# A hybrid decoder step on eight cores: value blocks requested later, sample products in one job, a third key and value buffer, gates ahead of key turns

## The diff under test

- The buffers `kvo` and the semaphores `kv_out` are three instead of two; ACT waits for the stores of the row three before.
- In tiles 4 to 7 the section of the gates (3) stands right behind q on PE, ahead of the turn and the rows, and its silu on ACT ahead of the copies.
- ACT asks for the value block of tile `tt - 3` at the end of tile `tt` (3 to 6), and for those of tiles 4 to 7 after jobs 1, 3, 5 and 7.
- The samples' steps are moved: on PE q from job 4 to 8 and the weighing from 16 to 20; on DVE all three products from jobs 4, 5 and 6 to job 8, the spreading from 9 to 12, the end from 16 to 20; on ACT the exponentials from 8 to 10; on POOL and SP ones and windows from 8 to 10.
- POOL issues `load_a(0)` after row 7 of pair 0 instead of after row 15.

```diff
@@ -317,7 +317,7 @@
     here = A.off
-    b.kvo = [A.alloc("kvo", [256], F32) for _ in range(2)]
+    b.kvo = [A.alloc("kvo", [256], F32) for _ in range(3)]
     b.kb = A.alloc("krows", [4, 128], BF16)
@@ -347,7 +347,7 @@
     b.y_out = [sem("b_y_out0"), sem("b_y_out1")]
-    b.kv_out = [sem("b_kv_out0"), sem("b_kv_out1")]
+    b.kv_out = [sem("b_kv_out%d" % i) for i in range(3)]
     b.kc_in = sem("b_kc_in")
@@ -718,9 +718,9 @@
         return [tt for tt, sec in PIECES[j] if sec == s]
-    TAIL_B = {4: 1, 16: 2, 34: 3}
-    TAIL_B_ACT = {8: 1, 34: 3}
-    TAIL_B_DVE = {4: 0, 5: 1, 6: 2, 9: 3, 16: 4}
+    TAIL_B = {8: (1,), 20: (2,), 34: (3,)}
+    TAIL_B_ACT = {10: (1,), 34: (3,)}
+    TAIL_B_DVE = {8: (0, 1, 2), 12: (3,), 20: (4,)}
     TAIL_A = {42: 1}
@@ -730,8 +730,8 @@
 
-        e.wait_ge(*b.kv_out[0].at(g * 16 + 14))
-        e.wait_ge(*b.kv_out[1].at(g * 16 + 15))
+        for x in range(g * 16 + 13, g * 16 + 16):
+            e.wait_ge(*b.kv_out[x % 3].at(x))
         e.wait_ge(*b.pool.at(("k", g * 16 + 15)))
@@ -796,18 +796,19 @@
             e.wait_ge(*b.act.at(("kvo", x)))
-            e.tensor_copy(out=b.V[:, 16 + t16, :], in_=b.kvo[x % 2][:, 128:256]).then_inc(*b.pool.up(("v", x)))
+            e.tensor_copy(out=b.V[:, 16 + t16, :], in_=b.kvo[x % 3][:, 128:256]).then_inc(*b.pool.up(("v", x)))
             if g and t16 == 0:
...
                 e.wait_ge(*b.ktp.at((x - 4) // 4))
-            e.tensor_copy(out=b.kb[:, t16 % 4, :], in_=b.kvo[x % 2][:, 0:128]).then_inc(*b.pool.up(("k", x)))
+            e.tensor_copy(out=b.kb[:, t16 % 4, :], in_=b.kvo[x % 3][:, 0:128]).then_inc(*b.pool.up(("k", x)))
 
...
             rows(0, t16)
-        e.wait_ge(*n.dve.at(("xn", 31)))
-        load_a(0)
+            if t16 == 7:
+                e.wait_ge(*n.dve.at(("xn", 31)))
+                load_a(0)
         start_done(e)
@@ -816,7 +817,7 @@
             for j in range(NJ):
-                if j == 8:
+                if j == 10:
                     e.wait_ge(*b.t_dve.at(("prod", g, 2)))
@@ -960,14 +961,16 @@
                     values(g, tt)
-                else:
+                    if g == 0:
+                        turn_x(e, tt + 1)
+                section(g, "b", PP, 3, tt, b.pe, (b.act.at(("gb", g, tt)),))
+                if tt >= 4:
                     if tt > 4:
...
                         rows(g, t16)
-                if g == 0 and tt + 1 < NT:
-                    turn_x(e, tt + 1)
-                section(g, "b", PP, 3, tt, b.pe, (b.act.at(("gb", g, tt)),))
+                    if g == 0 and tt + 1 < NT:
+                        turn_x(e, tt + 1)
                 if g and tt == 1:
@@ -1006,8 +1009,8 @@
                     section_a(g, tt, 3)
-                if j in TAIL_B:
-                    tail_b(g, TAIL_B[j])
+                for seg in TAIL_B.get(j, ()):
+                    tail_b(g, seg)
             tail_a(g, 0)
@@ -1085,22 +1088,24 @@
                 e.activation(out=by_residue(b.qz[0][0:64, tt // 4 * WB:(tt // 4 + 1) * WB], tt), in_=by_token(bk(("b", g, tt, 0))[0:64, :]), func=AF.Copy, scale=cst["qscale"][0:64, g:g + 1]).then_inc(*b.act.up(("q", g, tt)))
+                if g == 0 and tt < 4:
+                    shift_act(e, tt + 1)
+                e.wait_ge(*b.pe.at((g, tt, 3)))
+                if g:
+                    e.wait_ge(*b.fin.at((g - 1, tt)))
+                e.activation(out=b.gbs[:, tk], in_=bk(("b", g, tt, 3))[:, :], func=AF.Silu).then_inc(*b.act.up(("gb", g, tt)))
                 if tt >= 4:
...
                             conv_done(e, g - 1)
-                        if x >= 2:
-                            e.wait_ge(*b.kv_out[x % 2].at(x - 2))
-                            e.wait_ge(*b.pool.at(("k", x - 2)))
-                        e.activation(out=b.kvo[x % 2], in_=bk(("b", "kv", x))[:, 0:256], func=AF.Copy).then_inc(*b.act.up(("kvo", x)))
-                if g == 0 and tt + 1 < NT:
-                    shift_act(e, tt + 1)
-                e.wait_ge(*b.pe.at((g, tt, 3)))
-                if g:
-                    e.wait_ge(*b.fin.at((g - 1, tt)))
-                e.activation(out=b.gbs[:, tk], in_=bk(("b", g, tt, 3))[:, :], func=AF.Silu).then_inc(*b.act.up(("gb", g, tt)))
+                        if x >= 3:
+                            e.wait_ge(*b.kv_out[x % 3].at(x - 3))
+                            e.wait_ge(*b.pool.at(("k", x - 3)))
+                        e.activation(out=b.kvo[x % 3], in_=bk(("b", "kv", x))[:, 0:256], func=AF.Copy).then_inc(*b.act.up(("kvo", x)))
+                    if g == 0 and tt + 1 < NT:
+                        shift_act(e, tt + 1)
                 if g and tt == 1:
@@ -1108,12 +1113,10 @@
                         squares_act(e, tt + 2)
-                if tt >= 2:
-                    values_in(g, tt - 2)
+                if 3 <= tt < 7:
+                    values_in(g, tt - 3)
             if g == 0:
                 start_done(e)
-            values_in(g, 6)
-            values_in(g, 7)
             tail_b(g, 0)
@@ -1127,6 +1130,8 @@
                     e.activation(out=a.cgs, in_=bk(("a", g, tt, 1))[:, :], func=AF.Copy).then_inc(*a.act.up(("cg", u)))
+                if j in (1, 3, 5, 7):
+                    values_in(g, 4 + j // 2)
                 if j == 25:
@@ -1137,8 +1142,8 @@
                         silu(g, tt)
-                if j in TAIL_B_ACT:
-                    tail_b(g, TAIL_B_ACT[j])
+                for seg in TAIL_B_ACT.get(j, ()):
+                    tail_b(g, seg)
             inverse(g, 7, NJ - 1)
@@ -1329,8 +1334,8 @@
                     normed(g, tile_done(j - 2))
-                if j in TAIL_B_DVE:
-                    tail_b(g, TAIL_B_DVE[j])
+                for seg in TAIL_B_DVE.get(j, ()):
+                    tail_b(g, seg)
             normed(g, 7)
@@ -1404,9 +1409,9 @@
                     rows = slice(t16 * 128, (t16 + 1) * 128)
-                    e.dma_start(out=O["k_p"][rows, gc], in_=b.kvo[x % 2][:, 0:128]).then_inc(*b.kv_out[x % 2].up(None, 16))
+                    e.dma_start(out=O["k_p"][rows, gc], in_=b.kvo[x % 3][:, 0:128]).then_inc(*b.kv_out[x % 3].up(None, 16))
                     for hh in range(2):
-                        e.dma_start(out=O["v_p"][rows, g * 128 + hh * 64:g * 128 + (hh + 1) * 64], in_=b.kvo[x % 2][:, 192 - hh * 64:256 - hh * 64]).then_inc(*b.kv_out[x % 2].up(x, 16))
+                        e.dma_start(out=O["v_p"][rows, g * 128 + hh * 64:g * 128 + (hh + 1) * 64], in_=b.kvo[x % 3][:, 192 - hh * 64:256 - hh * 64]).then_inc(*b.kv_out[x % 3].up(x, 16))
                 values_out(g, tt)
@@ -1426,7 +1431,7 @@
         last_out(7)
-        stage_end(e, b.kv_out[0].at(), b.kv_out[1].at(), b.y_out[0].at(), b.y_out[1].at(), b.ks_out.at(), b.kc_in.at(), b.vc_in.at(),
+        stage_end(e, b.kv_out[0].at(), b.kv_out[1].at(), b.kv_out[2].at(), b.y_out[0].at(), b.y_out[1].at(), b.ks_out.at(), b.kc_in.at(), b.vc_in.at(),
                   b.v_out[0].at(), b.v_out[1].at(), b.v_in[0].at(), b.v_in[1].at(), b.v_in[2].at(), a.y_out[0].at(), a.y_out[1].at(), a.cp_out.at(), a.cs_out.at(), a.par_in.at())
```

## The program it belongs to

```python
h = rmsnorm(x, g) * (1 + scale) + shift
z = h @ w_in
bg, cg, xv, ga, q, k, v, gb = split_cols(z, [W_A, W_A, W_A, W_A, W_B, W_B, W_B, W_B])
y_a, conv_new = short_conv(bg, cg, xv, cw, cb, conv_prev)     # B * conv3(C * x)
y_a = y_a * jax.nn.silu(ga)
# prompt: windows (128, 1), (512, 4), (2048, 16), ALiBi, 16 heads of 64, merged by denominators
o = dilated_attn_prompt(q, k, v, slopes)
k_new, v_new = k[:, L - keep:], v[:, L - keep:]               # last 2048 rows are outputs
# samples: the same windows over a cached k and v
o = dilated_attn_decode(q, k, v, buf_k, buf_v, slopes)
y_b = o.reshape(Bn, L, W_B) * jax.nn.silu(gb)
out = jnp.concatenate([y_a, y_b], axis=-1) @ w_out
```

## Where the time went without the edit

| | us |
|---|---|
| median of the runs shown (2) | 3018.01 |
| lowest and highest run | 2923.14 and 3112.88 |
| the profiled execution | 2922.28 |
| its span, slowest core (core 4) | 2920.3 |
| spans of the eight cores | 2869.1 to 2920.3 |
| mean granted TensorE clock, core 4 | 0.953 |

### One profiled run, no edit

How to read it: one execution, slowest core, us unless ns; L and a number is a source line. 1 busy time by engine, 2 the same in 40 slices (tenths; PEclk the granted TensorE clock), 3 DMA queues, 4 the chain that set the end, 5 groups by cost and what they waited for, 6 DMA issues and landing times.

```text
span 2920.3 us, 56095 instructions; the slowest of 8 cores (2869.1 to 2920.3 us)
## 1 busy us (share of the span) xinstructions
PE 2557.9 (88%) x18245; PEld 1503.2 (51%) x18554; DVE 1180.4 (40%) x2067; ACT 1315.8 (45%) x2525; POOL 601.0 (21%) x743
## 2 busy tenths in 40 slices
PE   5976998998998988988979989599998999999778
PEld 2443665655655655655646656244444555555333
DVE  2422553543535525515525535234343234333323
ACT  1632643634634625535436446333345455545412
POOL 0002121221221221211211213211123011122423
PEclk9988999999999999999999999799999999999889
DMA  8756135044063082361451334642245312212464
GB/s 221 236 167 92 30 43 95 20 56 82 20 78 61 23 91 45 28 102 31 31 98 28 52 71 79 142 93 79 73 152 157 69 36 53 60 41 38 95 212 157
DMA packets 400357, 243.54 MB, mean 83 GB/s; under 512 B 267351, under 2 KB 372847, under 8 KB 396993
## 3 DMA queue, kind: packets, MB, share of 16 engines
q1 hardware_dynamic: 230252, 184.24, 21.2%
q0 software_dynamic: 101520, 38.67, 14.9%
q10 hardware_dynamic: 68307, 17.04, 2.8%
HBM read 205.92 MB, written 72.87 MB: 95 GB/s over the span
## 4 chain that ended last, share of the span: by engine, by line
PE 61%; DMA 13%; DVE 9%; issue 8%; ACT 5%; SPq 3%; POOL 1%; ACTq 0%; DVEq 0%; another core or an unknown queue 0%; POOLq 0%
PE bank L948 9%; PE bank L1566 8%; PE bank L933 5%; PE bank L916 4%; PE bank L911 4%; DMA VD<-Vones 4%; PE bank L1884 4%; PE bank L2457 4%; PE bank L1587 4%; DMA v_p<-kvo 4%; PE bank L1986 4%; PE bank L870 3%; PE bank L1894 2%; PE bank L510 2%; DMA Kc<-ck 2%
## 5 line engine op out<-in xcount | busy, mean ns | idle before, releaser
L1065 ACT ACTIVATE pT<-bank 128x512 bf16<-128x512 f32 (+1 forms) x768 | 381.1, 554 | 295.3 <-PE bank L916 293.0
L948 PE MATMUL bank<-hT,panelA 128*128 128x512 bf16 x1408 | 384.8, 393 | 41.3 <-DVE t L1281 33.3
L870 PE MATMUL bank<-hT,panelB 128*128 128x512 bf16 x1204 | 288.8, 390 | 31.5 <-ACT hT L575 19.8
L916 PE MATMUL bank<-qz,kT 128*128 128x128 bf16 x2752 | 284.7, 223 | 0.0
L916 PEld LDWEIGHTS bank<-qz,kT 128*128 128x128 bf16 x2752 | 246.2, 117 | 63.3
L793 POOL TENSOR_TENSOR ybt<-inv,gbs 128x512 bf16<-128x512 f32 x64 | 155.2, 2425 | 498.6 <-DVE inv L1256 498.6
L933 PEld LDWEIGHTS bank<-pT,Vones 128*128 128x128 bf16 x2752 | 187.2, 99 | 135.0 <-issue 57.6
L933 PE MATMUL bank<-pT,Vones 128*128 128x128 bf16 x2752 | 223.1, 221 | 26.6 <-ACT pT L1065 15.7
L1566 PE MATMUL bank<-hT,yt 128*128 128x512 bf16 x1003 | 227.2, 382 | 20.3 <-DMA yt<-Ysc 19.2
L1248 DVE TENSOR_TENSOR acc<-bank,acc 128x512 f32<-128x512 f32 x256 | 176.2, 689 | 125.2 <-PE bank L933 121.8
L911 PE MATMUL bank<-c_nd,ident_d 128*128 128x512 bf16 (+1 forms) x512 | 179.4, 356 | 47.2 <-DVE prod L1159 19.9
(11 more groups left out here) (267 smaller groups left out, 4008.4 us busy)
## 6 DMA issues: line engine op xcount, KB each, us to landing
xbuf<-xp SPq DMA_DIRECT2D x64, 512.0 KB, 5.8
yt<-Ysc SPq DMA_DIRECT2D x24, 1024.0 KB, 6.0
awp<-ada_w_e SPq DMA_DIRECT2D x12, 1024.0 KB, 10.7
awp<-ada_w_o SPq DMA_DIRECT2D x12, 1024.0 KB, 6.6
VD<-Vones SPq DMA_DIRECT2D x64, 128.0 KB
Vones<-VD ACTq DMA_DIRECT2D x64, 128.0 KB, 3.0
k_p<-kvo SPq DMA_DIRECT2D x128, 64.0 KB, 1.8
v_p<-kvo SPq DMA_DIRECT2D x256, 32.0 KB, 1.7
```

Source lines behind the costliest of these rows:

```text
L870: i = e.matmul(p[:, :], lhsT=W[:, k, s * 128:(s + 1) * 128], rhs=hT[:, k, tt * 512:(tt + 1) * 512], start=k == 0, stop=k == 7)
L916: i = e.matmul(bb[hh][:, col:col + 128], lhsT=kv[pi][:, kn, r, :], rhs=q_block(pi, hh, n_, r), start=False, stop=True, skip_group_check=True)
L948: i = e.matmul(open_bank[0][:, :], lhsT=TP[:, k, sec * 128:(sec + 1) * 128], rhs=hT[:, k, tt * 512:(tt + 1) * 512], start=k == 0, stop=k == 7)
L1065: e.activation(out=b.pT[j % 2][hh][:, 0:w], in_=bk(("b", "s", g, j, hh))[:, 0:w], func=AF.Exp, scale=float(SLOPES[2 * g + hh])).then_inc(* ...
```

## Forecast, written ahead of the run

PE was taken as the bound, busy 183 of some 206 us in each of pairs 1 to 7. Terms -37-13-21-7-11 = -89 from 2922.3 us gave 2833 us, own range 2808 to 2858, with rivals A, B and D 2785 to 2895.

## Measured

The edit saved 3.3% of the run time.

The changed kernel took 2818.57 us (median of 11 runs, 2811.42 to 3168.93), the kernel before 2922.60 us (median of 10 runs, 2897.19 to 3230.79). The ratio is 0.9668, with a 95% interval of 0.9632 to 0.9705: faster by 3.3%. The profiled execution of the changed kernel took 2825.2 us; the forecast was 2833, with 2808 to 2858 as its own range.

What follows compares the result with a forecast made beforehand.

Steps and rivals of the forecast that it cites:

- terms 3 and 4: Jobs: products in job 8 leave one PE wait of 3.9 us a pair, -21 us; sample weights in job 20, -7 us.
- term 1: Tiles 4 to 7 of pairs 1 to 7: third buffer, gates ahead and later V blocks cut PE's waits, -37 us.
- term 5: Pair 0, tiles 4 to 6: gates ahead and no wait for the row's bank shorten the cycle, -11 us.
- the turn now stands behind q and gates (3.4 us of PE), so this is covered: Tiles 4 to 7: row 0's store lands 0.9 us late for the fourth row, hidden; 2 us left for late landings.
- krows at 645.4. PE waits 2.4: Pair 2, turn 4: V tile 0's late store still delays krows, PE waiting 2.4 us; 12 us over pairs 2 to 6.
- qz term: Within term 1: PE's waits for qz, 15.1 us in 5 times, expected to be gone from PE's waits.
- Term 2: Start of the jobs, pairs 1 to 7: ACT no longer stands for V block requests ahead of the sample silu, -13 us.
- Rival C: Slower: ACT's five requests between exponentials block at 4.5 us each, PE loses 18 us a pair, 2977 us; chance 0.05.
- Rival A: Job 8: DVE's batch hits harder, clock low as long as in pair 2, +24 instead of -21, 2878 us; chance 0.15.
- Alone it gains nothing: Pair 0: panelA's earlier load ends PE's wait of 9.55 us, but PE waits that much longer for c_nd.
- B: Stores, not buffers: SP's queue and landings stay the limit, terms 1 and 5 shrink to -15 and 0, 2866 us; chance 0.16.
- D: Better: the wait of job 10 is half hidden and V tile 0 lands sooner, 2790 us; chance 0.12.

Runs made afterwards that it cites:

- Experiment 3: Changed kernel with the gates behind the rows again in all pairs, on PE and ACT: 2838.12 us, ratio 0.9662 to the kernel before (chip 1).
- experiment 1: Changed kernel with two key and value buffers again, all else as changed: 2861.2 us, ratio 0.978 to the kernel before (chip 1).
- experiment 2: Changed kernel with ACT's requests for the value blocks early again, as before the change: 2880.24 us, ratio 0.9795 to the kernel before (chip 1).
- experiment 4: Changed kernel with the samples' steps in their earlier jobs again: 2851.26 us, ratio 0.9764 to the kernel before (chip 1).
- Experiment 5: Changed kernel with pair 0's panelA load behind row 15 again (chip 2): one profile, no ratio; spans 2813.6 to 2855.9 us.
- experiment 8: Split with both others, with panelA's load of pairs 1 to 7 moved behind row 3: median 2840.27 us, against 2803.61 without the move (chip 3).
- experiment 7: Kernel before with the third key and value buffer and no other part of the change: 2925.14 us, ratio 0.9868 (chip 2).
- split version: Changed kernel with DVE's third product after job 9 instead of job 8: 2836.36 us, ratio 0.9573 to the kernel before (chip 2).
- split with both others: Split version plus gates ahead in pair 0 alone and c_nd's load ahead of POOL's memset: 2834.5 us, ratio 0.9563 (chip 2); 2803.61 us, 0.9639 (chip 3).

## Afterwards

### Why the prediction was right, and where it was not

**The total.** Forecast -89 in one execution; measured 97 us between the two profiled executions, 104 between the medians, and in stage one 87.5 by the mean of the cores. The forecast priced core 4 of one profile; from core 4 to core 7 its terms came out at -45, -10, -28 (terms 3 and 4) and -12. That the total came so near has some luck in it, since a mechanism of term 1 and one of term 5 were wrong.

**Term 1, projections: -37 forecast, -28.1 by the mean.** The direction was right, and three steps of it were not.
- The failed step is "the turn now stands behind q and gates (3.4 us of PE), so this is covered". It was told as an effect of the gates ahead. Experiment 3 puts the gates back and krows stays at 0.5: two sections stood between rows and turn in either order. What covers the landing is the third buffer (experiment 1). The gates ahead change something in pair 0 alone (term 5).
- "krows at 645.4. PE waits 2.4" did not come: krows fell to 3.2 us (4.2 by the mean), not 15. V tile 0's store was issued at 594.47 and was back before 608.25, when ACT asked, at most 13.8 us later; on core 4 before it took 19.3 (618.9 to 638.2). SP held 4.64 us for the two issues, not the 9.00 of the earlier trace rows.
- The qz term (15.1 in the earlier trace rows) was mostly core 4's own: by the mean over the cores before it is 2.6 us. That is why the mean gained less than the forecast and the slowest core (45) more. It was read as the kernel's from one core, and so were the slow matmuls added for it.

The gain fell short by the mean also through cores 6 and 7, which stand at 433.1 and 430.4 where the other six are at 414 to 417. Core 6 has 9.9 us of krows and 6.5 of "issue" there, core 7 has 11.3 of "issue" and 10 us at granted clock 0.50; on the other six krows is 1.8 us at most and "issue" 2.2. So the third buffer does not cover every landing.

**Term 2, start of the jobs: -13 forecast, -16.3 measured.** Right in its mechanism. The prediction counted five requests in jobs 1 to 7, but the code makes three (tiles 6 and 7 get their own blocks in job 25). In pair 2 they took 0.53 to 0.58 us each. In pairs 3 to 6 the second took 1.9 to 2.2, as here in pair 3, core 7:

```profile
844.08 2.10 ACTq L1060 DMA_DIRECT2D Vones<-VD  x1
```

That is under the 3.1 from which rival C would have cost more than the change gained, and the jobs of these pairs are no longer for it (119.5 to 120.4 us, against 120.8 in pair 2). Rival C fell by that. Taken back (experiment 2) the start of the jobs costs 29 to 32 us, twice the forecast. That the tiles ahead are shorter now, so that ACT comes to its wait earlier, would explain it and is argued only.

**Terms 3 and 4, products and weights: -28 forecast, -23.1 measured.** The wait forecast at 3.9 us came out at 3.87 in pair 2, and 31.5 us over nine; the clock stayed at 0.50 for some five us behind it, near the four of the earlier trace rows. The size was off since core 4's loss before was taken for the kernel's: its jobs were 988.5 us, over 4 more than the mean. Taken back (experiment 4) the jobs are 24 to 25 us longer. Rival A, with the clock low for ten us, fell. Nothing is seen behind L853: t is 3.5 us in all.

**Term 5, pair 0: -11 forecast, -20.0 by the mean, -11.7 from core 4 to core 7.** Here "Alone it gains nothing" failed for panelA's load. By the mean PE stood 16.0 us for panelA and 2.1 for c_nd before, and 12.4 for c_nd alone after: 10.3 of panelA's 16.0 came back as c_nd's, where all of it was forecast to. C_nd did hang on panelA, twice: POOL issued it 13.9 us behind the samples' projection before and 11.7 after, since the four issues of panelA (0.9 us each) no longer stand ahead of the memset, and it landed 12.1 us after its issue before and 8.9 after (means over the cores; on chip 2, 10.9 with the load late and 9.2 with it early). Experiment 5 finds a gain of the same kind from the other side. The Trainium skill's rule that transfers of all issuing engines interleave (DMA: Bandwidth & Descriptors, section "Issuing engines are not separate DMA queues"), by which the term would have been -1, did not show as a loss in pair 0: 236.0 us against 234.3 ahead of the samples' projection with the load early or late, within what executions differ by. It agrees with experiment 8, where beside the same megabyte a row store landed in 5.7 us instead of 1.6 and the projections grew by five us a pair.

Ahead of the samples' projection the gain is 12.6 us by the mean, and the runs give only part of it to the gates ahead, which the prediction had it from. PE's waits for DVE's xn are 2.7 us with them and 6.9 without (experiment 3; 6.7 before). But the wait of 3.49 for kvo in the earlier trace rows (3.6 by the mean) is gone with three buffers and gates behind too (experiments 3 and 7), and with two buffers and gates ahead (experiment 1): either is enough for it. The whole stretch is 240.2 with gates behind and 238.9 in the three others of chip 1, 243.5 with the third buffer alone and 246.2 before; how the rest divides stays open.

**Rivals.** B fell with krows at 3.2. D, a half-hidden wait and V tile 0 sooner, was right in its second half.

### What to carry to other kernels

A wait in one core's profile has to be found on the others before it is priced: here the forecast, read from one core, had the sum within 2 us of the mean over the cores and each term 3 to 9 us away from it. When a step is put on a different place of a ring, look at what stood between producer and consumer before: an order that gives the same distance gives nothing. And a batch on the second engine should be cut where the wait that it makes would lower the clock: here 1.8 us of slow matmuls stood behind a wait of 3.9, and a split in two jobs removed nearly all of the slow matmuls while it mostly moved the waiting to other banks.

### What had not been expected of the hardware

PE stopped in the middle of groups of matmuls on ready data, for 4 to 5 us in the changed kernel and up to 9.6 in the split version, with no semaphore between them. PE of core 7, changed kernel:

```profile
1171.43 0.78 PE L883 MATMUL bank<-panelB,hT 128*128 128x128 bf16 x11
1176.21 1.55 PE L883 MATMUL bank<-panelB,hT 128*128 128x128 bf16 x21 [4.00 <-issue]
```

The DMA view of 1165 to 1180 on that core (packets, MB, share of 16 engines), with panelA's load under way:

```profile
q0 software_dynamic: 3479, 0.88, 182.8%
...
q14 instruction: 1, 0.01, 0.2%
```

The stops of 1.5 us and more, in pairs 1 to 7: in the changed kernel on cores 6 and 7 alone, in its first profile (1.7 and 8.6 us) and on chip 3 (3.9 and 3.8). On chip 1 two buffers had them on five cores (2 to 9 us) and the other three versions on none; the kernel before had one of 1.8 us. On chip 2 all four versions had them, split on five cores (4 to 31 us), split with both others on five (2 to 24), panelA late on two (15 and 22), the third buffer alone on four (5 to 24). Split with both others had none on chip 3. So a version alone does not decide them, and the chip or the execution has a part. The projections of cores within one run differ by up to 49 us with them (split, 415 to 464). That a transfer of instructions behind panelA's packets is what PE waits for would fit the queue's one packet, but nothing here shows it; one such packet also stands in windows without a stop, and experiment 8 didn't decide it. The cause stays open.
